# Splitting the depth of the first key projection in two halves, with the modulation chunks reordered, on one Trainium2 core

## The chip, the cores and the metric

The kernel runs on one core of one Trainium2 chip. The metric is the device time of one execution in microseconds (us); lower is better. A core has a matrix engine (TensorE, PE in the rows), a vector engine (VectorE, DVE), a scalar engine (ScalarE, ACT), GpSimd (POOL), and SyncE (SP), which here only issues transfers. Each engine has its own queue of instructions and works through it in order; the engines wait for each other, and for transfers, by semaphores. All of it is in f32. Matrix products collect in eight accumulator banks of 128 x 512 f32.

## What is computed

Two transformer blocks over 256 latent tokens and 256 context tokens of width 1024: a block with gated linear attention and a mixture of experts, then a block of two attention layers. The change touches the beginning of the first block alone. There, cut from the reference:

```python
mod = silu(c) @ w_mod + b_mod                 # 6144 values; sh1, sc1, g1, sh2, sc2, g2 = its six parts of 1024
h  = _modulate(_rmsnorm(x, norm1_g), sh1, sc1)          # y * (1 + scale) + shift
mod_c = silu(c_ctx) @ w_mod + b_mod
hc = _modulate(_rmsnorm(ctx, norm1_g), csh1, csc1)
proj = h @ w_in                               # q (512), k (512), v (1024), r (1024); the same for hc
```

## The kernel before

**Modulation.** `w_mod` is loaded in chunks of 512 columns (2 MB each), `mod0` to `mod11`. Chunks 0 and 1 hold the shift (columns 0 to 1023), chunks 2 and 3 the scale. `mod(m)` in TensorE's program (line 562) multiplies both silu vectors by a chunk into one bank, `row{m}`: 8 products. ScalarE copies that bank to SBUF (line 1316), and `mod_cols` (line 550) turns the row into columns by 4 transposes into a bank `col{m}`, one chunk later: it is left pending until the next `mod`, or until `mod_flush`. VectorE adds up the column parts and the bias (`mod_col`, lines 1860 and 1861). When all four chunks are there, `coefficients` (lines 1868 and 1869) writes the factor and the summand of each of the 8 pieces of the depth.

**Modulated input.** `X` holds 4 tiles of 128 tokens (2 latent, 2 context). ScalarE sums the squares (line 1304) and forms the reciprocal root; VectorE's `norm_rows` (line 1850) scales the tiles to `xn`. `turn` in TensorE's program (line 581) transposes `xn` for each depth piece k, 4 transposes into one bank `turn0_{k}`; ScalarE (line 1324, even k) and VectorE (line 1876, odd k) read the bank, apply coefficients and write `hT[:, k, :]`, 128 x 512, in two instructions, latent and context.

**Keys.** `project_T` (line 610) multiplies the weights of one head, 8 depth pieces, by `hT`, 128 x 512, into one bank: 8 products for each of 4 heads. A product in f32 stands in the trace as two matmul rows where 512 columns are moved, so a head is 16 rows, and `mod(m)` 16 rows. A transpose is one row.

**Order of the work.** It is written out by hand. TensorE: `mod` 0 and 1, the transposes of depth pieces 0 to 5 (their banks are held back from reuse), `mod` 2 and 3, the pending columns, the transposes of pieces 6 and 7, key heads 0 and 1, `mod(4)`, key heads 2 and 3, `mod(5)`, the queries. SyncE issues the weights in the order of the list `loads`, each into a slot of 2 MB, waiting for the last use of what lay in the slot: `mod0`, `x`, `ctx`, `mod1`, `mod2`, `mod3`, the keys' weights `k`, `mod4` (slot of `mod0`), `q` (slot of `mod1`), `mod5` (slot of `mod4`), `v0` (slot of `k`), `mod6` (slot of `mod5`) and so on. GpSimd waits for `row3` and then issues the weights of the gates and the rest of the constants (lines 2445 to 2451). `Banks.open` hands out the banks in turn; a bank is taken when its last reader has signalled.

## Time and profile before

| | |
|---|---|
| median of 3 runs | 1036.72 us (1036.17 to 1038.57) |
| span of the profiled execution | 1037.2 us |
| its own time | not listed apart from the three; the span stands for it |
| TensorE busy | 953.9 us, 92% of the span |
| VectorE, ScalarE, GpSimd busy | 370.3, 292.4 and 31.0 us |
| moved by DMA | 220.92 MB, 213 GB/s over the span |
| mean granted TensorE clock | 0.986 of full speed |

TensorE is busy for 92% of the span, as an average over stages that differ. The chain of waits tells in each stretch which engine or transfer ended last, and the timeline tells what an engine did and for what it stood idle in brackets. The granted clock is given as a share of full speed: 1.00 is 2.4 GHz, 0.50 is 1.2 GHz.

### The profile page before, as it was taken

The page shows a single profiled execution, that of the slowest core. Times are in us where ns is not written, and L with a number is a line of the kernel's source. Part 1 is how long each engine was busy: PE and PEld are TensorE (multiplying, and loading weights), DVE is VectorE, ACT ScalarE, POOL GpSimd, SP SyncE. Part 2 cuts the span into 40 slices and gives each one's busy share as a digit, 9 for nine tenths or more (in the row PEclk, how much of TensorE's full clock was granted, in tenths as well). Part 3 has the DMA queues.
Part 4 walks back from the last instruction along what each step waited for, and adds up shares of the span by engine and source line. Part 5 has one row for each costly group of instructions (what it writes and reads, how often), then busy time and mean ns, then how long its engine had stood idle before and what let it go on. Part 6 is the DMA issues. An engine that isn't in the chain of part 4 may idle for free.

```text
span 1037.2 us, 11964 instructions
## 1 busy us (share of the span) xinstructions
PE 953.9 (92%) x4352; PEld 510.3 (49%) x4353; DVE 370.3 (36%) x876; ACT 292.4 (28%) x679; POOL 31.0 (3%) x53
## 2 busy tenths in 40 slices
PE   3899989999999889878877999999999999999998
PEld 1454446546444336323322655576454545676763
DVE  1200597624361000001000350485766423246452
ACT  3210543232322000000000341467666311225330
POOL 0100200000000000000000100000000000000000
PEclk8999999999999999999988999999999999999999
DMA  9955574489569999999999512205644104342411
GB/s 351 357 206 201 97 255 162 171 299 334 212 243 326 376 397 393 397 395 397 396 398 386 191 41 71 82 1 193 213 138 108 34 8 140 112 154 82 134 30 40
DMA packets 100750, 220.92 MB, mean 213 GB/s; under 512 B 2917, under 2 KB 5273, under 8 KB 100553
## 3 DMA queue, kind: packets, MB, share of 16 engines
q1 hardware_dynamic: 95520, 208.54, 55.9%
q0 software_dynamic: 2032, 6.84, 2.5%
q10 hardware_dynamic: 3128, 4.62, 1.2%
q8 instruction: 43, 0.70, 0.3%
q14 instruction: 27, 0.21, 0.1%
HBM read 214.48 MB, written 5.51 MB: 212 GB/s over the span
## 4 chain that ended last, share of the span: by engine, by line
PE 80%; DMA 8%; ACT 4%; SPq 3%; DVE 3%; issue 2%; ACTq 0%; DVEq 0%
PE bank L596 27%; PE bank L863 9%; PE bank L610 9%; DMA arena<-in_w_up_e_dram 5%; PE bank L876 4%; PE bank L893 4%; PE bank L1047 3%; PE bank L1066 3%; PE bank L562 3%; PE bank L888 3%; PE bank L1057 3%; DMA arena<-in_gla_w_in_dram 2%; SPq L1212 2%; PE bank L792 1%; SPq L1207 1%
## 5 line engine op out<-in xcount | busy, mean ns | idle before, releaser
L596 PE MATMUL bank<-arena 128*128 128x512 f32 (+3 forms) x672 | 269.9, 559 | 1.4 <-ACT arena L1443 0.7
L596 PEld LDWEIGHTS bank<-arena 128*128 128x128 f32 x672 | 125.9, 190 | 133.7 <-issue 124.1
L863 PE MATMUL bank<-arena 128*64 128x512 f32 x512 | 120.6, 625 | 13.1 <-issue 13.1
L610 PE MATMUL bank<-arena 128*128 128x256 f32 (+1 forms) x384 | 99.4, 417 | 4.0 <-DMA arena<-in_gla_w_in_dram 2.4
L610 PEld LDWEIGHTS bank<-arena 128*128 128x128 f32 x384 | 72.0, 190 | 32.2 <-issue 21.5
L863 PEld LDWEIGHTS bank<-arena 128*64 128x64 f32 x512 | 43.3, 144 | 87.0 <-issue 86.3
L876 PE MATMUL bank<-arena,con 128*64 128x512 f32 x272 | 62.1, 597 | 9.6 <-ACT con L1535 9.0
L562 PE MATMUL bank<-arena,silu_c 128*32 128x512 f32 x384 | 49.0, 633 | 8.4 <-DMA arena<-in_w_mod_dram 6.0
L1532 ACT ACTIVATE con<-bank 128x256 f32<-128x256 f32 x16 | 6.1, 384 | 177.6 <-PE bank L863 177.6
L2164 DVE TENSOR_TENSOR con<-con,bank 128x256 f32<-128x256 f32 x16 | 6.7, 420 | 135.4 <-ACT con L1532 135.4
L1047 PE MATMUL bank<-arena 64*128 64x512 f32 (+3 forms) x160 | 47.7, 545 | 2.2 <-ACT arena L1705 2.2
L1705 ACT ACTIVATE arena<-bank,small 128x512 f32<-128x512 f32 (+1 forms) x80 | 47.9, 613 | 0.5
L1716 ACT ACTIVATE arena<-bank 128x512 f32<-128x512 f32 (+1 forms) x80 | 37.7, 515 | 23.4 <-PE bank L1057 21.9
L1057 PE MATMUL bank<-con,arena 128*128 128x128 f32 x256 | 38.1, 280 | 3.6 <-ACT arena L1705 1.8
L876 PEld LDWEIGHTS bank<-arena,con 128*64 128x64 f32 x272 | 21.5, 136 | 39.3 <-issue 39.3
L2317 DVE TENSOR_REDUCE small<-bank 128x1 f32<-128x256 f32 (+1 forms) x64 | 33.9, 554 | 18.6 <-PE bank L1047 18.1
L1057 PEld LDWEIGHTS bank<-con,arena 128*128 128x128 f32 x256 | 29.0, 142 | 19.9 <-DVE arena L2337 9.6
L2167 DVE TENSOR_TENSOR gate_rows<-bank,gate_rows 128x512 f32<-128x512 f32 x16 | 11.1, 692 | 76.0 <-PE bank L876 76.0
L2337 DVE TENSOR_SCALAR arena<-arena,small 128x512 f32<-128x512 f32 (+1 forms) x80 | 34.6, 433 | 2.8
L1860 DVE TENSOR_REDUCE mod<-bank 128x8 f32<-128x32 f32 x24 | 4.5, 187 | 76.6 <-PE bank L550 76.6
L1894 DVE TENSOR_TENSOR arena<-bank,gate_rows 128x512 f32<-128x512 f32 x12 | 8.3, 692 | 63.5 <-PE bank L596 63.5
L562 PEld LDWEIGHTS bank<-arena,silu_c 128*32 128x32 f32 x384 | 10.6, 113 | 38.4 <-issue 27.4
(351 smaller groups left out, 1067.7 us busy)
## 6 DMA issues: line engine op xcount, KB each, us to landing
arena<-in_w_gate_e_dram SPq DMA_DIRECT2D x16, 2048.0 KB, 20.0
arena<-in_w_up_e_dram SPq DMA_DIRECT2D x16, 2048.0 KB, 20.3
arena<-in_w_down_e_dram SPq DMA_DIRECT2D x16, 2048.0 KB, 19.8
arena<-in_w_mod_dram SPq DMA_DIRECT2D x12, 2048.0 KB, 11.8
arena<-in_mod_w_dram SPq DMA_DIRECT2D x12, 2048.0 KB, 8.5
arena<-in_gla_w_in_dram SPq DMA_DIRECT2D x6, 2048.0 KB, 10.8
arena<-in_ab_w_in_dram SPq DMA_DIRECT2D x6, 2048.0 KB, 16.4
arena<-in_cd_w_in_dram SPq DMA_DIRECT2D x6, 2048.0 KB, 7.8
```

The source lines that it names most:

```text
L562: mm = pe.matmul(ps[32 * j:32 * j + 32, :], silu_c[:, blk, k, :], w[:, k, :], start=(k < 4), stop=(k >= 4), tile_position=(0, 32 * j))
L596: mm = pe.matmul(ps[:, 0:n], lhs[:, k, tile * P:(tile + 1) * P], w[:, k, c0:c0 + n], start=(k == 0), stop=(k == kd_ - 1))
L610: mm = pe.matmul(ps[:, i * n:(i + 1) * n], w[:, k, c * P:(c + 1) * P], rhs[:, k, 0:n], start=(k == 0), stop=(k == KC - 1))
L863: mm = pe.matmul(up_b[64 * j:64 * j + 64, :], h[:, k, :], blocks[:, g + n:u + n + 1:u - g, :], start=(k == 0), stop=(k == KC - 1), tile_po ...
L876: mm = pe.matmul(dn_b[64 * q:64 * q + 64, :], ffT[:, kc % 2, 64 * (kc // 2):64 * (kc // 2) + 64], w2[:, kc, 512 * q:512 * q + 512], start= ...
L893: mm = pe.matmul(ps[GD * v:GD * v + GD, n * T:(n + 1) * T], w[:, k, at:at + GD], rhs[:, k, 0:T], start=(k == 0), stop=(k == KC - 1), tile_ ...
L1047: mm = pe.matmul(ps[:, 0:(hi - lo) * P], q, k, start=True, stop=True)
L1057: mm = pe.transpose(ps[:, i * P:(i + 1) * P], prob[u % 4][:, i * P:(i + 1) * P], ident)
L1705: act.activation(prob[u % 4][:, 0:(hi - lo) * P], ps[:, 0:(hi - lo) * P], ACT.Exp, bias=per_unit(at_max, u), accum_out=per_unit(at_den, u) ...
L1716: act.activation(probT[g % 2][:, j, 0:hi - lo, P * (t % 2):P * (t % 2) + P], ps[:, 0:(hi - lo) * P].rearrange("p (k t) -> p k t", t=P), AC ...
L2317: dve.tensor_reduce(per_unit(at_max, u), ps[:, 0:(hi - lo) * P], AX.X, ALU.max, negate=True)\
L2337: dve.tensor_scalar(p, p, rden, None, ALU.mult).then_inc(p_scaled, 1)
```

## The change

The modulation chunks are computed in the order 0, 2, 1, 3 (the names `mod0` to `mod3` stay with the positions, so `mod1` is now the first half of the scale). After two of them the shift and the scale of depth pieces 0 to 3 are known; `coefficients` and `turn` are split in two halves by a new semaphore `coef_first`. The keys' weights come in two transfers of 1 MB into the same slot, pieces 0 to 3 right behind `mod1`, pieces 4 to 7 behind `mod3` with a semaphore of their own. TensorE's program does the first four depth pieces of each head in `keys_part`, leaves the four accumulations open in held banks, and completes them once pieces 4 to 7 are there.

```diff
     def hold(self, names):
-        self.held = [self.at[x][0] for x in names]
+        self.held = self.held + [self.at[x][0] for x in names]
...
-        mod_chunks = [(0, c) for c in range(12)] + [(1, c) for c in range(6)] + [(2, c) for c in range(6)]
+        mod_chunks = [(0, c) for c in (0, 2, 1, 3)] + [(0, c) for c in range(4, 12)] + [(1, c) for c in range(6)] + [(2, c) for c in range(6)]
...
+            if m == 1:
+                for name, ks in (("k", slice(0, 4)), ("k_rest", slice(4, KC))):
+                    loads.append((name, [(slice(0, P), ks, cols_of(w_in, 512, 512)[:, ks, :])], 2, KC, 512))
+        loads.append(loads.pop(3))
...
-            for m in range(2):
-                mod(m)
-            turn(0, xn, range(0, 6))
-            banks.hold([f"turn0_{k}" for k in range(6)])
-            for m in range(2, 4):
-                mod(m)
+            mod(0)
+            turn(0, xn, range(0, 4))
+            mod(1)
             mod_flush()
+
+            def keys_part(h, ks):
+
+                w = weights(pe, "k")
+                if ks[0]:
+                    pe.wait_ge(k_rest_in, 16)
+                ps = banks.open(pe, f"k{h}", k_ready, h + 1) if ks[0] == 0 else banks.banks[banks.at[f"k{h}"][0]]
+                for k in ks:
+                    if h == 0:
+                        wait_turned(0, k)
+                    mm = pe.matmul(ps[:, :], w[:, k, h * P:(h + 1) * P], hT[:, k, :], start=(k == 0), stop=(k == KC - 1))
+                if ks[-1] == KC - 1:
+                    banks.filled(f"k{h}", mm)
+                    last_use["k"] = f"k{h}"
+
+            keys_part(0, range(0, 4))
+            keys_part(1, range(0, 4))
+            banks.hold(["k0", "k1"])
+            mod(2)
+            keys_part(2, range(0, 4))
+            banks.hold(["k2"])
+            mod(3)
+            turn(0, xn, range(4, 6))
+            mod_flush()
+            keys_part(3, range(0, 4))
+            banks.hold(["k3"])
+            turn(0, xn, range(6, KC))
             banks.give_back()
-            turn(0, xn, range(6, KC))
             for h in range(HG):
-                project_T(f"k{h}", "k", [h], 512, hT, k_ready, h + 1, turned=0 if h == 0 else None)
+                keys_part(h, range(4, KC))
                 if h == 1:
                     mod(4)
...
-            for m in range(4):
-                mod(m)
-            turn(0, hT, [(0, T, 0), (T, 512, 1)])
+            mod(0)
+            mod(1)
+            turn(0, hT, [(0, T, 0), (T, 512, 1)], ks=range(0, 4, 2), sem_=coef_first)
+            mod(2)
+            mod(3)
+            turn(0, hT, [(0, T, 0), (T, 512, 1)], ks=range(4, KC, 2))
...
-            for m in range(4):
-                mod_col(m)
-            dve.wait_ge(modcol_ready, 4)
-            for m in range(2):
-                coefficients(m, mod1[:, 8:16, m], mod1[:, 0:8, m], column("norm1_g"))
-            turn(0, hT, [(0, T, 0), (T, 512, 1)])
+            for half, sem_ in ((0, coef_first), (1, coef_ready)):
+                mod_col(2 * half)
+                mod_col(2 * half + 1)
+                dve.wait_ge(modcol_ready, 2 * half + 2)
+                s4 = slice(4 * half, 4 * half + 4)
+                for m in range(2):
+                    coefficients(m, mod1[:, 8 + 4 * half:12 + 4 * half, m], mod1[:, 4 * half:4 * half + 4, m],
+                                 column("norm1_g")[:, s4], s4, sem_)
+                turn(0, hT, [(0, T, 0), (T, 512, 1)], ks=range(4 * half + 1, 4 * half + 4, 2), sem_=sem_)
```

TensorE from the first modulation chunk to the last key head, before (`silu_c` operands are `mod`, `mod_rows` are `mod_cols`, `con,arena` are the transposes of `turn`, `arena` alone with 512 columns are keys, with 256 the queries):

```order
L562 MATMUL bank<-arena,silu_c 32x512 x16
L550 MATMUL bank<-con,mod_rows 128x128 x4
L581 MATMUL bank<-con,arena 128x128 x24
L562 MATMUL bank<-arena,silu_c 32x512 x8
L550 MATMUL bank<-con,mod_rows 128x128 x4
L562 MATMUL bank<-arena,silu_c 32x512 x8
L550 MATMUL bank<-con,mod_rows 128x128 x8
L581 MATMUL bank<-con,arena 128x128 x8
L610 MATMUL bank<-arena 128x512 x16
L562 MATMUL bank<-arena,silu_c 32x512 x8
L610 MATMUL bank<-arena 128x512 x16
L562 MATMUL bank<-arena,silu_c 32x512 x8
```

The same stretch of TensorE with the change:

```order
L569 MATMUL bank<-arena,silu_c 32x512 x8
L588 MATMUL bank<-con,arena 128x128 x16
L569 MATMUL bank<-arena,silu_c 32x512 x8
L557 MATMUL bank<-con,mod_rows 128x128 x8
L661 MATMUL bank<-arena 128x512 x8
L569 MATMUL bank<-arena,silu_c 32x512 x8
L661 MATMUL bank<-arena 128x512 x4
L569 MATMUL bank<-arena,silu_c 32x512 x8
L557 MATMUL bank<-con,mod_rows 128x128 x4
L588 MATMUL bank<-con,arena 128x128 x8
L557 MATMUL bank<-con,mod_rows 128x128 x4
L661 MATMUL bank<-arena 128x512 x4
```

Behind these rows come the transposes of pieces 6 and 7 and the second halves: 8 products of heads 0 and 1, `mod4`, 8 products of heads 2 and 3, `mod5`. The transposes of pieces 0 to 3 moved ahead of `mod1`; half of the key products moved ahead of and between `mod2` and `mod3`; and 8 products stand between `mod4` and `mod5`, where there were 16.

SyncE's queue from its start to the query weights, before:

```order
L1207 DMA arena<-in_w_mod_dram 128x8x512
L1222 DMA X<-in_x_dram 128x2x1024
L1223 DMA X<-in_ctx_dram 128x2x1024
L1207 DMA arena<-in_w_mod_dram 128x8x512 x3
L1207 DMA arena<-in_gla_w_in_dram 128x8x512
L1207 DMA arena<-in_w_mod_dram 128x8x512
L1207 DMA arena<-in_gla_w_in_dram 128x8x512
```

SyncE's queue with the change:

```order
L1241 DMA arena<-in_w_mod_dram 128x8x512
L1256 DMA X<-in_x_dram 128x2x1024
L1257 DMA X<-in_ctx_dram 128x2x1024
L1241 DMA arena<-in_w_mod_dram 128x8x512
L1241 DMA arena<-in_gla_w_in_dram 128x4x512
L1241 DMA arena<-in_w_mod_dram 128x8x512 x2
L1235 DMA arena<-in_gla_w_in_dram 128x4x512
L1241 DMA arena<-in_w_mod_dram 128x8x512
L1241 DMA arena<-in_gla_w_in_dram 128x8x512
```

The first half of the key weights moved ahead of two modulation chunks; the sum of bytes up to the second half's end is as before.

VectorE ahead of the first modulated tiles, before (two more pairs of `L1860` and `L1861`, for `mod0` and `mod1`, stand ahead of these rows):

```order
L1860 TENSOR_REDUCE mod<-bank 128x8
L1861 TENSOR_TENSOR mod<-mod,colv 128x8
L1860 TENSOR_REDUCE mod<-bank 128x8
L1861 TENSOR_TENSOR mod<-mod,colv 128x8
L1868 SCALAR_TENSOR_TENSOR coef<-mod,colv 128x8
L1869 COPY coef<-mod 128x8
L1868 SCALAR_TENSOR_TENSOR coef<-mod,colv 128x8
L1869 COPY coef<-mod 128x8
L1876 TENSOR_SCALAR arena<-bank,coef 128x256 x8
```

The same place with the change, from the end of the scaling of the rows:

```order
L1897 TENSOR_REDUCE mod<-bank 128x8
L1898 TENSOR_TENSOR mod<-mod,colv 128x8
L1897 TENSOR_REDUCE mod<-bank 128x8
L1898 TENSOR_TENSOR mod<-mod,colv 128x8
L1905 SCALAR_TENSOR_TENSOR coef<-mod,colv 128x4
L1906 COPY coef<-mod 128x4
L1905 SCALAR_TENSOR_TENSOR coef<-mod,colv 128x4
L1906 COPY coef<-mod 128x4
L1913 TENSOR_SCALAR arena<-bank,coef 128x256 x4
```

The coefficients moved ahead of the columns of `mod2` and `mod3`, with half as many elements each, and so did half of the tiles.

## Rows read from the trace of the kernel before

**Rows 1.** Page: span, busy time by engine, shares of the chain
```profile
span 1037.2 us, 11964 instructions
...
PE 953.9 (92%) x4352; PEld 510.3 (49%) x4353; DVE 370.3 (36%) x876; ACT 292.4 (28%) x679; POOL 31.0 (3%) x53
...
PE 80%; DMA 8%; ACT 4%; SPq 3%; DVE 3%; issue 2%; ACTq 0%; DVEq 0%
```
**Rows 2.** Chain that ended last: start us, us, what; the first 70 us
```profile
...
16.33 21.48 DMA arena<-in_gla_w_in_dram
...
37.85 14.00 PE bank L610 x32
51.85 1.85 PE bank L562 x16
53.70 13.93 PE bank L610 x32
67.64 1.85 PE bank L562 x16
```
**Rows 3.** Timeline of TensorE, 11 to 38.5 us: start us, us, what, count, idle before
```profile
...
12.81 3.26 PE L562 MATMUL bank<-arena,silu_c 128*32 128x512 f32 x16 [0.99 <-ACT silu_c L1342]
20.07 3.64 PE L562 MATMUL bank<-arena,silu_c 128*32 128x512 f32 x16 [4.00 <-DMA arena<-in_w_mod_dram]
23.65 1.12 PE L550 MATMUL bank<-con,mod_rows 128*128 128x128 f32 x4
24.55 3.40 PE L581 MATMUL bank<-con,arena 128*128 128x128 f32 x24
27.89 1.92 PE L562 MATMUL bank<-arena,silu_c 128*32 128x512 f32 x16
...
30.92 1.92 PE L562 MATMUL bank<-arena,silu_c 128*32 128x512 f32 x16 [0.52 <-DMA arena<-in_w_mod_dram]
...
33.65 0.63 PE L550 MATMUL bank<-con,mod_rows 128*128 128x128 f32 x4 [0.22 <-ACT mod_rows L1316]
34.11 1.30 PE L581 MATMUL bank<-con,arena 128*128 128x128 f32 x8
37.85 1.12 PE L610 MATMUL bank<-arena 128*128 128x512 f32 x2 [2.43 <-DMA arena<-in_gla_w_in_dram]
```
**Rows 4.** Busy us (instructions) of PE, PEld, DVE, ACT, POOL; granted clock, DMA share, GB/s
```profile
...
18.00:19.00 1.00, 0.00 (x0) 0.00 (x0) 0.21 (x1) 0.95 (x4) 0.00 (x0) 0.99 1.04 383
19.00:20.00 1.00, 0.00 (x0) 0.00 (x0) 1.00 (x2) 0.16 (x1) 0.00 (x0) 0.50 1.06 389
...
25.00:26.00 1.00, 1.00 (x7) 1.00 (x6) 0.17 (x1) 0.00 (x0) 0.00 (x0) 0.60 1.05 387
...
36.00:37.00 1.00, 0.00 (x0) 0.00 (x0) 1.00 (x4) 1.00 (x4) 1.00 (x4) 1.00 1.05 387
```
**Rows 5.** Timeline of all engines, 18 to 40 us, VectorE, ScalarE and GpSimd rows
```profile
...
18.79 2.74 DVE L1850 TENSOR_SCALAR arena<-X,rstd 128x1024 f32<-128x1024 f32 x4 [6.66 <-ACT rstd L1310]
...
32.91 0.60 ACT L1316 ACTIVATE mod_rows<-bank 128x512 f32<-128x512 f32 x1 [2.44 <-PE bank L562]
...
33.53 1.96 POOL L2446 DMA_DIRECT2D gate_a<-in_gla_w_gate_a_dram  x2 [31.29 <-PE bank L562]
...
34.31 0.19 DVE L1860 TENSOR_REDUCE mod<-bank 128x8 f32<-128x32 f32 x1 [0.46 <-PE bank L550]
...
35.52 3.76 ACT L1324 ACTIVATE arena<-bank,coef 128x256 f32<-128x256 f32 x8 [2.02 <-DVE coef L1869]
```
**Rows 6.** Timeline of SyncE's queue, 50 to 70 us
```profile
...
53.77 0.37 SPq L1207 DMA_DIRECT2D arena<-in_w_mod_dram  x1
```
**Rows 7.** A stretch of 2 us, columns as in rows 4
```profile
...
60.00:62.00 2.00, 2.00 (x6) 0.86 (x5) 0.00 (x0) 0.60 (x1) 0.00 (x0) 1.00 0.43 159
```
**Rows 8.** Chain that ended last, later pieces that are transfers
```profile
...
123.30 8.10 DMA arena<-in_w_mod_dram
...
530.17 24.05 DMA arena<-in_w_up_e_dram
```

More of the change, by code:

```diff
@@ L138, in give_back @@
         self.order += self.held
+        self.held = []
     def filled(self, name, ins):
@@ L361, in build @@
                           (0, 1, 3, 5)[m], KC, 512))
-        GLA_COLS = {"k": 512, "q": 0, "v0": 1024, "v1": 1536, "r0": 2048, "r1": 2560}
-        FRONT_LOADS = [("k", 2), (4, 0), ("q", 1), (5, 0), ("v0", 2), (6, 0), ("v1", 1), (7, 0), (8, 0), (9, 0), ("r0", 2),
+            if m == 1:
+                for name, ks in (("k", slice(0, 4)), ("k_rest", slice(4, KC))):
+                    loads.append((name, [(slice(0, P), ks, cols_of(w_in, 512, 512)[:, ks, :])], 2, KC, 512))
+        loads.append(loads.pop(3))
+        GLA_COLS = {"q": 0, "v0": 1024, "v1": 1536, "r0": 2048, "r1": 2560}
+        FRONT_LOADS = [(4, 0), ("q", 1), (5, 0), ("v0", 2), (6, 0), ("v1", 1), (7, 0), (8, 0), (9, 0), ("r0", 2),
                        (10, 0), ("r1", 1), (11, 0), (12, 2), (13, 0), (14, 2), (15, 1), ("o0", 0), ("o1", 2), (16, 1),
@@ L429, in build @@
                         fills["ab3c"] = (gates_slot, count[gates_slot])
+            if ld[0] == "k_rest":
+                continue
             s = ld[2]
@@ L444, in build @@
         early_columns = cols["ones"][0]
-        con_rest_in = sem("con_rest_in")
+        con_rest_in, k_rest_in = sem("con_rest_in"), sem("k_rest_in")
         con_in, rows_in, gains_in, small_w_in = sem("con_in"), sem("rows_in"), sem("gains_in"), sem("small_w_in")
@@ L458, in build @@
         modcol_ready = sem("mod_cols_ready")
-        coef_ready = sem("coef_ready")
+        coef_ready, coef_first = sem("coef_ready"), sem("coef_first")
         rstd_ready = sem("rstd_ready")
@@ L1202, in fill @@
                 name, parts, s, kdim, n = ld
+                if name == "k_rest":
+                    rows, ks, src = parts[0]
+                    sp.dma_start(view(slot_at(s), kdim, n)[rows, ks, :], src).then_inc(k_rest_in, 16)
+                    return
                 if in_slot[s] is not None:
@@ L1316, in mod, with turn @@
                 act.activation(mod_rows[:, m % 2, :], ps[:, :], ACT.Copy).then_inc(row_ready, 1)
-            def turn(use, dst, cs, at=0):
-                act.wait_ge(coef_ready, max(c for _, _, c in cs) + 1)
-                for k in range(0, KC, 2):
+            def turn(use, dst, cs, at=0, ks=range(0, KC, 2), sem_=coef_ready):
+                act.wait_ge(sem_, max(c for _, _, c in cs) + 1)
+                for k in ks:
                     ps = banks.wait(act, f"turn{use}_{k}")
@@ L1861, in mod_col, with coefficients, turn @@
                 dve.tensor_tensor(dst, dst, inner(bias, 2), ALU.add).then_inc(modcol_ready, 1)
-            def coefficients(u, scale, shift, gain_col):
+            def coefficients(u, scale, shift, gain_col, ks=slice(0, KC), sem_=coef_ready):
                 if gain_col is None:
-                    dve.tensor_scalar(coef[:, u, 0, :], scale, 1.0, None, ALU.add)
+                    dve.tensor_scalar(coef[:, u, 0, ks], scale, 1.0, None, ALU.add)
                 else:
-                    dve.scalar_tensor_tensor(coef[:, u, 0, :], scale, 1.0, gain_col, ALU.add, ALU.mult)
-                dve.tensor_copy(coef[:, u, 1, :], shift).then_inc(coef_ready, 1)
-            def turn(use, dst, cs, at=0):
-                dve.wait_ge(coef_ready, max(c for _, _, c in cs) + 1)
-                for k in range(1, KC, 2):
+                    dve.scalar_tensor_tensor(coef[:, u, 0, ks], scale, 1.0, gain_col, ALU.add, ALU.mult)
+                dve.tensor_copy(coef[:, u, 1, ks], shift).then_inc(sem_, 1)
+            def turn(use, dst, cs, at=0, ks=range(1, KC, 2), sem_=coef_ready):
+                dve.wait_ge(sem_, max(c for _, _, c in cs) + 1)
+                for k in ks:
                     ps = banks.wait(dve, f"turn{use}_{k}")
```

## Prediction, made before the changed kernel ran

> **What bounds the kernel now.** I read the page first: the span is 1037.2 us, TensorE is busy for 92% of it, and 80% of the chain that ended last is TensorE, 8% transfers [rows 1]. So the whole is bound by TensorE's program, and a change pays if it takes idle time out of that program, or adds some. The change touches the first 70 us, so I read the chain there: up to 37.8 us it hangs on the transfer of the key weights, and from 37.85 us it is TensorE without a gap: 14.00 us of keys, 1.85 us of `mod4`, 13.93 us of keys, and `mod5` from 67.64 us [rows 2]. Then TensorE's timeline ahead of the keys shows what waits there are: 4.00 us ahead of `mod1`, 0.52 ahead of `mod3`, 0.22 ahead of the last columns, 2.43 ahead of the first key product [rows 3]. Last the granted clock, stretch by stretch: it fell to 0.50, which is 1.2 GHz, at 19.0 us, while TensorE stood idle since 16.07, and came back to 1.00, 2.4 GHz, at 25.8 us (0.60 as a mean over 25 to 26 is 0.8 us at half) [rows 4]. The point to compare is the start of `mod5`: behind it both kernels do the same work in the same order.
>
> **What goes.** The order of the transfers is the first step. They run at 383 to 391 GB/s with every DMA engine busy [rows 4], so splitting the key weights makes nothing arrive sooner as a whole; only the order counts. Measured spacing of 2 MB: (37.81 - 20.07) / 3, from `mod1` over `mod2`, `mod3` and `k`, is 5.9 us. With the change the first half of the keys' weights lands at some 23 us, `mod2` at 29, `mod3` at 35, the second half at 38. From the walk below they are wanted at 31.1, 38.1, 43.5 and some 52 us. So all three waits for transfers and columns between 20 and 38 us go: 0.52 + 0.22 + 2.43 = 3.17 us.
>
> **What is added, walked through TensorE's new order.**
> - The transposes of pieces 0 to 3 now come ahead of `mod1`, and they want all four scaled tiles: VectorE ends at 18.79 + 2.74 = 21.53 us [rows 5], so TensorE starts at 21.6 instead of 20.07. That is 1.5 us more idle time.
> - 16 transposes: the 24 of before took 3.40 us from 24.55 [rows 3], 1.25 us of it at half clock and 2.15 at full [rows 4], so one costs (1.25 / 2 + 2.15) / 24 = 0.116 us at full and 0.23 at half clock. 16 x 0.23 = 3.7 us, to 25.3 us.
> - `mod1` costs 3.64 us at half clock and 1.92 at full [rows 3]. If the clock rises at 25.8 us again, 0.5 us of it is at half (14% of the work), and 0.86 x 1.92 = 1.65 us at full: 27.45 us.
> - The columns of `mod1` wait for ScalarE's copy. The same step of before, from the end of `mod3` at 32.84 to the start of its columns at 33.65, took 0.81 us, and the columns 0.63 [rows 3, 5]. The columns of `mod0` fill 0.5 us of that. So the flush ends at 28.9 us, with 0.3 us idle.
> - Then TensorE has nothing to do until the first tile of `hT` is there. From the end of the last columns, 34.28, to the first `turn` instruction on ScalarE, 35.52, it was 1.24 us [rows 3, 5]; VectorE has the same count of small instructions now. A tile takes two of the eight instructions that made up 3.76 us, 0.94 us [rows 5]. 28.9 + 1.24 + 0.94 = 31.1 us: a new wait of 2.2 us, which before lay beneath the wait for the key weights.
> - From 31.1 us TensorE is without a gap. Until `mod5` it does all the key products, 27.93 us; `mod2`, `mod3` and `mod4`, 3 x 1.85 [rows 2]; two groups of columns, 2 x 0.5; 16 transposes, 1.85. Sum 36.3 us, so `mod5`'s turn comes at 67.4 us, against 67.6. Opening four accumulations and completing them later adds no instruction; I price it at nothing, since the banks that they need are read long before. The copies of the heads take 0.60 us each, as the row copies do [rows 5], each beneath 3.5 us of the next products.
> - The coefficients of the second half and tiles 4 and 5 lie beneath 3.5 us of head 3's first half: 1.24 + 0.94 = 2.2 us. Tiles 6 and 7 lie beneath two products, 1.75 us against 0.94.
>
> **What is queued behind.** `mod5` goes into `mod4`'s slot, so SyncE issues it when `mod4` has been read. Before, that was at 53.77 us [rows 6], and 13.93 us of keys hid it. Now `mod4` ends 7.0 us (half of 13.93) ahead of 67.4, at 60.4, and `mod5` is issued at 60.5. A transfer of that size with the queue empty took 8.10 us from issue to the product that waits for it, at 123.30 us [rows 8]. So `mod5` starts at 68.6 us: a second new wait, 1.1 us. The lower bound of that price is 0: the DMA engines were done with the old `mod5` in 60 to 62 us (busy for 0.43 of 2 us, so at 60.9) [rows 7], 7.1 us after the issue. I take 8.10, since TensorE waits for the signal. The next loads (`v0` into the keys' slot, `mod6`) move with the keys' end and have over 13 us of cover. GpSimd's gate weights hung on the fourth modulation product, 33.53 us [rows 5]; that goes to some 45.5 us, and their first reader stands behind all the queries: no cost.
>
> **The sum.** `mod5` starts at 68.6 us instead of 67.6: 1.0 us later. Checked by waits: +1.5 +0.3 +2.2 +1.1 - 3.17 = +1.9, less the work at half clock, 4.2 us instead of 5.7, of which half is lost: -0.75. That gives +1.2; I take +1.1. Later waits don't swallow it: the transfers on the chain further on, at 123.30 us and in the experts at 530.17 us [rows 8], are issued when TensorE has freed a slot, so they shift as a whole. Against the profiled execution, 1037.2 us, the sum is 1038.3; the median of the runs is 1036.72, 0.5 below that span, so the prediction for the median is 1036.72 + 1.1 = **1037.8 us**, no difference that a measurement of this kernel shows (0.2%, 2.1 us).
>
> **A rule weighed.** In the trace the clock fell during an idle time of 4.00 us, and did not fall during one of 2.43 us: 1.00 in 36 to 37 us [rows 3, 4]. So I let the new gap of 2.2 us, 28.9 to 31.1, cost its length and no more. The Trainium skill, page "TensorE: Matmul & The Clock Gate", section "HAM oscillation — how this bites in real kernels", says that a wait for data between bursts of matmuls can put the engine back to its lower clock, so that each burst starts cold. By that the gap would also cost speed behind it, which is the third rival; the row of 2.43 us speaks against it.
>
> **Rivals.**
> 1. *The clock rises too late (slower).* TensorE starts 1.5 us later, and with transposes. If the clock is still at half when `mod1` runs, `mod1` lasts from 25.3 to 28.95, its columns run from 29.8 to 30.9 (1.12 us at half clock [rows 3]), and the first key product comes at 33.1 us: 2.0 us later than in the walk. 1036.7 + 1.1 + 2.0 = 1039.8 us. For it: before, the clock needed until 25.8 us although work began at 20.07. Against it: TensorE would be without a gap from 21.6 to 25.8. It decides at one point, whether the clock is up by some 26 us. Chance 0.20.
> 2. *The new waits are hidden (faster).* If the first tiles were ready when the columns end, and `mod5` landed when wanted, 2.2 + 1.1 us go: 1034.5 us. It would take a shorter path from columns to tile than 34.28 to 36.46, and nothing in the change shortens it. Chance 0.12.
> 3. *The clock falls again in the gap ahead of the keys (slower).* In the stretch at half clock of before, 5.7 us of work lost 2.85. The same again gives 1040.6 us. Chance 0.06.
> 4. *Only the landing of `mod5` is hidden* (7.1 us instead of 8.1): 1036.7 us, no difference. Chance 0.10.
> 5. *The change does not do what it says:* if the second half of the key weights still gated the keys. It lands at 38 and is wanted at 52 us, so 14 us of cover; no chance of its own.
>
> **How the numbers follow.** My forecast, a shift of +1.1 us, has 0.52. It is 1.0 us short of the bound of "slower", so I give 0.08 of its chance to that side. Faster: rival 2, 0.12. Within 0.2%: 0.44 + 0.10 = 0.54. Slower: 0.20 + 0.06 + 0.08 = 0.34. The range goes from 1035.0, next to rival 2's time, to 1040.0, just past rival 1's.
>
> **What would show it.** Right: TensorE's first transposes start at 21.6 us, the clock rises near 25.8, the first key product runs at 31.1 with the wait put down to VectorE's or ScalarE's tile, no wait for a transfer until `mod5`, and there one of about 1 us. Wrong, and in which step: key products before 30 us (the column path); a wait for `in_gla_w_in` or for `mod2` or `mod3` ahead of 60 us (the order of the transfers); a clock of 0.50 behind 26 us (rival 1), or a second fall (rival 3); a gap inside the key products (banks or tiles late); a difference behind `mod5` that is not the shift (then a later wait swallowed or added to it).

## The result and the profile after

| | before | changed |
|---|---|---|
| median of the runs taken together | 1037.46 us (5 runs) | 1041.02 us (5 runs, 1039.70 to 1041.88) |
| ratio | | 1.0032, 95% interval 1.0021 to 1.0043 |
| span of the profiled execution | 1037.2 us | 1038.7 us |
| device time of that execution | not known | 1040.51 us |

The changed kernel is slower by 3.3 us by the ratio. The forecast was 1037.8 us, no difference, with a range up to 1040.0. Note the last two rows: an execution's device time is 1.8 us above its span (1040.51 against 1038.7, and the same within 0.1 us in every other execution with both numbers). So the first profiled execution of before, at a span of 1037.2, stood for an estimated 1039.0 us (1037.2 + 1.8), 1.5 above the median of its kernel. The two profiled spans differ by 1.5 us only, the medians by 3.6.

The page of the profile after has the same shape as [rows 1]; the whole is still TensorE's program.

```profile
span 1038.7 us, 11977 instructions
...
PE 954.3 (92%) x4352; PEld 511.9 (49%) x4353; DVE 370.6 (36%) x880; ACT 292.5 (28%) x679; POOL 31.0 (3%) x53
...
PE 80%; DMA 7%; ACT 4%; DVE 3%; issue 2%; SPq 2%; ACTq 0%; DVEq 0%
...
```

TensorE's timeline after, against [rows 3]: start us, us, what, count, idle time before it.

```profile
...
21.73 3.67 PE L588 MATMUL bank<-con,arena 128*128 128x128 f32 x16 [5.46 <-DVE arena L1887]
25.34 2.25 PE L569 MATMUL bank<-arena,silu_c 128*32 128x512 f32 x16
27.52 1.45 PE L557 MATMUL bank<-con,mod_rows 128*128 128x128 f32 x8
31.02 7.10 PE L661 MATMUL bank<-arena 128*128 128x512 f32 x16 [2.05 <-ACT arena L1358]
38.06 1.92 PE L569 MATMUL bank<-arena,silu_c 128*32 128x512 f32 x16
39.91 3.70 PE L661 MATMUL bank<-arena 128*128 128x512 f32 x8
43.54 1.92 PE L569 MATMUL bank<-arena,silu_c 128*32 128x512 f32 x16
...
47.20 3.60 PE L661 MATMUL bank<-arena 128*128 128x512 f32 x8
...
51.51 7.03 PE L661 MATMUL bank<-arena 128*128 128x512 f32 x16
58.47 1.92 PE L569 MATMUL bank<-arena,silu_c 128*32 128x512 f32 x16
60.33 7.13 PE L661 MATMUL bank<-arena 128*128 128x512 f32 x16
68.40 1.93 PE L569 MATMUL bank<-arena,silu_c 128*32 128x512 f32 x16 [0.94 <-DMA arena<-in_w_mod_dram]
...
```

The waits of 0.52 and 2.43 us for transfers and that of 0.22 us for the copy of a row are gone. The reader sees instead 5.46 us of idle time ahead of the first transposes (`L588`), 2.05 ahead of the first key product (`L661`), put down to ScalarE's tile, and 0.94 ahead of `mod5` (68.40), put down to the transfer. Here are the granted clock (last column but two) around its rise, against [rows 4], then VectorE's end of the scaling and first tile, against [rows 5], and SyncE's issue of `mod5`, against [rows 6]:

```profile
...
19.00:20.00 1.00, 0.00 (x0) 0.00 (x0) 1.00 (x2) 0.32 (x1) 0.00 (x0) 0.61 1.05 387
...
25.00:26.00 1.00, 1.00 (x6) 0.21 (x9) 0.00 (x0) 0.00 (x0) 0.00 (x0) 0.50 1.05 387
26.00:27.00 1.00, 1.00 (x16) 0.24 (x8) 0.00 (x0) 0.00 (x0) 0.00 (x0) 0.97 1.04 383
...
```

```profile
...
18.94 2.74 DVE L1887 TENSOR_SCALAR arena<-X,rstd 128x1024 f32<-128x1024 f32 x4 [6.66 <-ACT rstd L1344]
...
29.86 1.90 DVE L1913 TENSOR_SCALAR arena<-bank,coef 128x256 f32<-128x256 f32 x4
```

```profile
...
60.46 0.37 SPq L1241 DMA_DIRECT2D arena<-in_w_mod_dram  x1
...
```

Step by step, the walk through the changed order came out:

| | forecast | measured |
|---|---|---|
| first transposes | 21.6 us | 21.73 |
| their end, start of `mod1` | 25.3 | 25.34 |
| clock back at 1.00 | 25.8 | 26.1 (0.97 as a mean over 26 to 27) |
| end of `mod1`, of its columns | 27.45, 28.9 | 27.6, 29.0 |
| first key product | 31.1 | 31.02 |
| issue of `mod5` | 60.5 | 60.46 |
| wait ahead of it, its start | 1.1, 68.6 | 0.94, 68.40 |

So what was wrong has to be sought in what this was subtracted from, or behind `mod5`. From the start of `mod5` to the end of the span it was 969.6 us before and 970.3 after.

### The profile page after: what moved, and what is told of

It reads as the page before. It is cut to its first block, busy times and chain, and to the rows that moved or that the text cites. A ratio compares the mean times of both kernels' runs of the same rounds, so it can differ in the third digit from the quotient of the medians.

```text
span 1038.7 us, 11977 instructions
## 1 busy us (share of the span) xinstructions
PE 954.3 (92%) x4352; PEld 511.9 (49%) x4353; DVE 370.6 (36%) x880; ACT 292.5 (28%) x679; POOL 31.0 (3%) x53
## 4 chain that ended last, share of the span: by engine, by line
PE 80%; DMA 7%; ACT 4%; DVE 3%; issue 2%; SPq 2%; ACTq 0%; DVEq 0%
PE bank L603 27%; PE bank L893 9%; PE bank L617 6%; DMA arena<-in_w_up_e_dram 5%; PE bank L906 4%; PE bank L923 4%; PE bank L569 3%; PE bank L1077 3%; PE bank L1096 3%; PE bank L918 3%; PE bank L1087 3%; PE bank L661 2%; SPq L1246 2%; DMA arena<-in_w_mod_dram 2%; PE bank L822 1%
## 5 line engine op out<-in xcount | busy, mean ns | idle before, releaser
L603 PEld LDWEIGHTS bank<-arena 128*128 128x128 f32 x672 | 125.9, 190 | 133.7 <-issue 124.1
L617 PE MATMUL bank<-arena 128*128 128x256 f32 x320 | 71.4, 381 | 1.5 <-ACT arena L1742 1.5
L617 PEld LDWEIGHTS bank<-arena 128*128 128x128 f32 x320 | 60.0, 190 | 14.3 <-issue 6.5
L661 PE MATMUL bank<-arena 128*128 128x512 f32 x64 | 28.6, 597 | 2.1 <-ACT arena L1358 2.1
```

What stands on the lines that cost most here:

```text
L603: mm = pe.matmul(ps[:, 0:n], lhs[:, k, tile * P:(tile + 1) * P], w[:, k, c0:c0 + n], start=(k == 0), stop=(k == kd_ - 1))
L617: mm = pe.matmul(ps[:, i * n:(i + 1) * n], w[:, k, c * P:(c + 1) * P], rhs[:, k, 0:n], start=(k == 0), stop=(k == KC - 1))
L661: mm = pe.matmul(ps[:, :], w[:, k, h * P:(h + 1) * P], hT[:, k, :], start=(k == 0), stop=(k == KC - 1))
```

## Experiments

Below, "head" is the start of `mod5` in a profile and "rest" is its span less the head. Ratios are against runs of the kernel before on the same chip; their intervals are of 95%. A profile shows one execution, a ratio rests on 5 to 12 of the version.

### Both kernels again

The two kernels were run again without an edit, to see in several profiles what the first 70 us are in each.

> The kernel before, unchanged, for a second profile and more spans. In the first profile of it mod5 starts at 67.56 us and 969.6 us follow; its span, 1037.2 us, stands above what the medians suggest. Theory H (the measured 3.3 us between the kernels arise ahead of mod5, through the clock): the head is always the landing of the key weights at 37.8 us, so mod5 starts at 67.3 to 67.8 us again, and the spans of other runs are spread through the part behind it. Theory L (the first profile caught a late landing of the key weights or a slow tail of the kernel before): mod5 starts earlier than 67 us, or the part behind it is 1 us or more below 969.6. Ratio to before 1.000 by either.

> The kernel before, unchanged, a third profile. The key weights landed at 37.81 us in the first profile and at 36.20 in the second, where mod1 to mod3 landed alike (5.42 us apart). Theory (the first profile caught a late landing, the tiles' path sets the start otherwise): landing at 36.2 to 36.4 us, first key product at 36.6, mod5 at 66.3. Rival (both landings are as common): 37.8 and 67.5 again.

> The kernel before, unchanged, a fourth profile. The key weights landed at 37.8, 36.2 and 36.4 us in the first three; if 37.8 is the rarer case, mod5 starts at 66.2 to 66.5 us again. The part behind mod5 was 969.6 to 970.3 us in all three, where the median of the runs, less 1.8 us and 66.4, leaves 969.1.

> The kernel before, unchanged, a fifth profile. mod5 at 66.2 to 66.5 us if the late key weights are the rarer case (67.6 if not); the part behind it was 969.6, 970.3, 970.0 and 969.9 us, where the median of the runs leaves 969.1. A value of 969 or less says that the profiles only sampled its upper half.

> The changed kernel, unchanged, for a second profile. Its first profile has the clock up at 26.0 us, the first key product at 31.02, mod5 at 68.40, and 970.3 us behind it. Theory H: in other executions the clock rises later, and mod5 starts at up to 70.4 us. Theory L: mod5 starts at 68.2 to 68.7 us again, since nothing in the head waits for something that varies, and the ratio of 1.003 comes from the kernel before. Ratio 1.003 by either.

> The changed kernel, unchanged, a third profile. If what lies ahead of mod5 varies only through the clock's rise (26.0 and 26.2 us in the first two profiles, mod5 at 68.40 and 68.62), mod5 starts between 68.3 and 70.4 us and the excess over 68.4 is that of the first key product over 31.0.

> The changed kernel, unchanged, a fourth profile. mod5 started at 68.40, 68.62 and 69.36 us with the clock up at 26.0, 26.2 and 26.9; a value in 68.3 to 70.4 again, and the sum of head and rest as in the walk: 970 us behind mod5.

> The changed kernel, unchanged, a fifth profile. mod5 started at 68.40, 68.62, 69.36 and 69.71 us; the last had the clock at 0.50 from 31.8 to 35.2 us and the first 16 key rows at 8.80 us instead of 7.10. If late rise and second fall make the difference beyond the walk, each further profile shows one of the three patterns, with mod5 at 68.4 to 68.6 (neither), up to 69.4 or more (late rise) or 69.7 or more (fall).

> The changed kernel, unchanged, a sixth profile, as the fifth. The part behind mod5 was 970.3, 969.1, 969.7 and 968.0 us; a mean of the two new ones near 969.5 says that nothing behind mod5 is slower by itself.

| | key weights landed | first key product | head | rest |
|---|---|---|---|---|
| before, first profile | 37.81 us | 37.85 | 67.56 | 969.6 |
| before, four more | 36.20, 36.38, 36.24, 36.40 | 36.60, 36.77, 36.63, 36.80 | 66.28, 66.45, 66.32, 66.48 | 970.3, 970.0, 969.9, 970.2 |
| changed, six | both halves by 36.6 | 31.02, 31.22, 31.95, 30.62, 30.85, 31.60 | 68.40, 68.62, 69.36, 69.71, 68.16, 69.06 | 970.3, 969.1, 969.7, 968.0, 969.7, 969.2 |

In 12 more runs the kernel before took 1037.63 us (median; ratio 1.0007, 0.9998 to 1.0016), in 5 more the changed kernel took 1040.08 us (1.0039, 1.0026 to 1.0051); the runs of the kernel before beside them have a median of 1037.10 us.

The first profile of before was not typical. TensorE's timeline of the fourth one, against [rows 3]:

```profile
...
20.03 3.28 PE L562 MATMUL bank<-arena,silu_c 128*32 128x512 f32 x16 [3.69 <-DMA arena<-in_w_mod_dram]
...
30.87 1.92 PE L562 MATMUL bank<-arena,silu_c 128*32 128x512 f32 x16 [1.62 <-DMA arena<-in_w_mod_dram]
...
33.60 0.63 PE L550 MATMUL bank<-con,mod_rows 128*128 128x128 f32 x4 [0.22 <-ACT mod_rows L1316]
...
36.63 13.97 PE L610 MATMUL bank<-arena 128*128 128x512 f32 x32 [1.27 <-ACT arena L1324]
...
66.32 1.92 PE L562 MATMUL bank<-arena,silu_c 128*32 128x512 f32 x16
...
```

and the granted clock in it, against [rows 4]: it read 0.50 from 20.5 to 23.9 us only (0.73 and 0.57 as means over these two slices, 0.50 between them), where in the first profile it read so from 19.0 to 25.8.

```profile
...
20.00:21.00 1.00, 0.97 (x8) 0.37 (x12) 1.00 (x3) 0.00 (x0) 0.00 (x0) 0.73 1.04 383
...
23.00:24.00 1.00, 1.00 (x8) 0.76 (x5) 0.00 (x0) 0.60 (x1) 0.00 (x0) 0.57 1.05 387
...
```

The wait ahead of the first key product is 1.27 us instead of 2.43, and it is put down to ScalarE's tile: the key weights are there, and the path columns, coefficients, tile sets the start. The wait ahead of `mod3` is longer for it, 1.62 us instead of 0.52, since TensorE was done sooner with the work ahead of it. `mod1`, `mod2` and `mod3` landed 5.42 us apart in these profiles. In the first one the key weights came 6.94 us behind `mod3`, and 5.41 and 5.42 in the two others that record both landings. `mod4`, behind them in the queue, landed at 48.42 in the first and at 47.80 to 48.58 in the four others: the queue lost nothing that shows, one load was finished late. Why is open. The same lateness of 1.5 us met another load in a version below: `mod3` at 32.36 us, and there the key weights behind it came late as well, at 37.78.

The fourth profile of the changed kernel showed what the third rival named. The granted clock in it:

```profile
...
29.00:30.00 1.00, 0.00 (x0) 0.00 (x0) 0.93 (x7) 0.54 (x2) 0.00 (x0) 1.00 1.04 385
31.00:32.00 1.00, 1.00 (x3) 0.38 (x2) 0.36 (x1) 0.39 (x1) 0.00 (x0) 0.89 1.04 383
...
33.00:34.00 1.00, 1.00 (x3) 0.45 (x2) 0.00 (x0) 0.00 (x0) 0.00 (x0) 0.50 1.06 391
...
35.00:36.00 1.00, 1.00 (x3) 0.43 (x3) 0.00 (x0) 0.00 (x0) 0.00 (x0) 0.90 1.06 387
...
```

and its first key products, and `mod5`:

```profile
...
30.62 8.80 PE L661 MATMUL bank<-arena 128*128 128x512 f32 x16 [2.05 <-ACT arena L1358]
...
69.71 1.92 PE L569 MATMUL bank<-arena,silu_c 128*32 128x512 f32 x16 [0.95 <-DMA arena<-in_w_mod_dram]
...
```

The clock fell at 31.8 us (0.89 as a mean over 31 to 32), behind the gap of 2.05 us, and stayed at 1.2 GHz until 35.2. The first 16 key rows took 8.80 us instead of 7.10. So a gap of 2 us in this place costs its length in five profiles of six, and 1.7 us more in one. The Trainium skill, page "TensorE: Matmul & The Clock Gate", section "HAM oscillation — how this bites in real kernels", describes a fall of the clock in a wait for data between two bursts of matmuls, so that the next burst starts cold; the trace agrees in this execution (1.00 in 29 to 30 us, 0.50 in 33 to 34, the wait being for ScalarE's tile) and not in the other five. The rise varies as well: by the same reading it came at 26.1, 26.4, 27.8 and 26.8 us in the profiles with heads of 68.40, 68.62, 69.36 and 69.06, and in the two others `mod1` ran from its start, at 25.3 and 25.5 us, at the full pace of 1.92 us. The late ones are the first rival in part (the expectations above give the second and third of these times somewhat early).

### The transposes behind mod1

```diff
             mod(0)
-            turn(0, xn, range(0, 4))
             mod(1)
             mod_flush()
+            turn(0, xn, range(0, 4))
```

> The changed kernel with the transposes of pieces 0 to 3 behind mod1 and its columns instead of ahead of mod1. My walk: mod1 starts at 20.1 again and ends at 23.8, its columns at 25.6, the transposes at 27.6, the first key product at 28.0 instead of 31.0, mod5 at 65.4 instead of 68.4 with the same wait of 1 us in front of it. 3.0 us below the changed kernel, so some 1038 us, ratio to before 1.000. Rival (the late start of the transposes costs nothing, since the chain goes through the coefficients anyway): under 1 us below the changed kernel, ratio 1.002 to 1.003.

Measured 1035.08 us, ratio 0.9985 (0.9976 to 0.9994): 5.0 us below the median of the changed kernel beside it, 2.0 below that of the kernel before (1.6 by the ratio, 0.6 to 2.5 by its interval).

```profile
...
20.28 3.64 PE L569 MATMUL bank<-arena,silu_c 128*32 128x512 f32 x16 [3.55 <-DMA arena<-in_w_mod_dram]
23.85 1.44 PE L557 MATMUL bank<-con,mod_rows 128*128 128x128 f32 x8
25.13 1.91 PE L588 MATMUL bank<-con,arena 128*128 128x128 f32 x16
27.34 7.11 PE L661 MATMUL bank<-arena 128*128 128x512 f32 x16 [0.31 <-ACT arena L1358]
...
64.69 1.92 PE L569 MATMUL bank<-arena,silu_c 128*32 128x512 f32 x16 [0.90 <-DMA arena<-in_w_mod_dram]
...
```

`mod1` starts when its chunk has landed, the transposes fill the time that the copy and the coefficients need, and the wait ahead of the keys is 0.31 us. The head is 64.69 us, 3.9 below the 68.62 of the changed kernel beside it, where 3.0 were expected: the first key product came 0.7 us earlier than forecast, since columns and transposes behind `mod1` ran at the full pace (1.44 and 1.91 us), and the changed kernel was 0.2 us later than its first profile. The rival, that the place of the transposes costs nothing, fell. The late start of TensorE is not all of it: the place of the transposes also decides whether the chain of columns, coefficients and tile is covered.

### mod4 earlier, and later in the kernel before

In the changed kernel, and the same in ScalarE's program:

```diff
                 keys_part(h, range(4, KC))
-                if h == 1:
+                if h == 0:
                     mod(4)
```

> The changed kernel with mod4 behind the first head's second half instead of the second's, so that 12 products instead of 8 stand between mod4 and mod5. My step: the wait for the transfer ahead of mod5, 0.94 us in the profile, goes, mod5 starts at 67.5 us, and the time falls by 0.9 us to some 1040 us (ratio 1.002). Rival (that wait is only moved to the next transfer): mod5 starts earlier but mod6 or the queries wait, and the time stays at 1041.

Measured 1038.07 us, ratio 1.0013 (1.0004 to 1.0022).

```profile
...
54.98 1.92 PE L569 MATMUL bank<-arena,silu_c 128*32 128x512 f32 x16
56.84 10.57 PE L661 MATMUL bank<-arena 128*128 128x512 f32 x24
67.33 1.92 PE L569 MATMUL bank<-arena,silu_c 128*32 128x512 f32 x16
...
```

The wait is gone and `mod5` starts at 67.33 instead of 68.62 us, of which 0.25 is an earlier start of everything. The wait did not come back ahead of `mod6`, which starts 16.26 us behind `mod5` in every profile. By the medians it brought 2.0 us, twice of what the head shows; but with five runs of the changed kernel beside it the intervals of the two ratios leave anything from 0.4 to 4.9 us, and the profile is of the fastest of its eleven executions (1036.93 us). The mirror of it, in the kernel before:

```diff
                 project_T(f"k{h}", "k", [h], 512, hT, k_ready, h + 1, turned=0 if h == 0 else None)
-                if h == 1:
+                if h == 2:
                     mod(4)
```

> The kernel before with mod4 behind the third key head instead of the second, so that 8 products instead of 16 stand between mod4 and mod5, as in the changed kernel. By the walk it costs the wait for the landing alone: mod5 at 66.3 + 1.0 = 67.3 us (or 68.5 if the key weights land late again), ratio 1.001. If something else hangs on mod4's place (the version with it one head earlier fell by 2.0 us where 1.1 was in the head), it costs 2 us, ratio 1.002, and the part behind mod5 is 1 us longer than 970.

Measured 1039.57 us, ratio 1.0023 (1.0013 to 1.0032).

```profile
...
57.49 1.93 PE L562 MATMUL bank<-arena,silu_c 128*32 128x512 f32 x16
59.34 7.13 PE L610 MATMUL bank<-arena 128*128 128x512 f32 x16
67.54 1.92 PE L562 MATMUL bank<-arena,silu_c 128*32 128x512 f32 x16 [1.06 <-DMA arena<-in_w_mod_dram]
...
```

The same wait, 1.06 us, appears in the kernel before as soon as 8 products stand where 16 were: that is the queue effect of the forecast by itself. The runs show 2.1 us by the medians and 2.4 by the ratio (1.3 to 3.3), the head 1.1, and the rest in its profile was 968.6 us, shorter than the kernel before's, not longer. So the second half of the expectation came out in the time and not in the profile. That profile shows the fastest of its eleven executions (1037.89 us), so it can't tell where the runs' other 1 us lies.

### Both edits

> The changed kernel with both edits: the transposes of pieces 0 to 3 behind mod1 and its columns, and mod4 one head earlier. If the two prices are independent, the first key product comes at 27.3 us, mod5 at 63.8 with no wait ahead of it, 0.9 us below the version with the transposes alone (64.69), and the time is 1033.8 to 1034.2 us, ratio to before 0.997. Rival (the late mod5 was a cover for the next load): mod5 early, but a new wait ahead of mod6 or the queries, ratio 0.9985 again.

Measured 1035.51 us, ratio 0.9982 (0.9972 to 0.9991).

```profile
...
27.48 7.10 PE L661 MATMUL bank<-arena 128*128 128x512 f32 x16 [0.30 <-ACT arena L1358]
...
63.85 1.92 PE L569 MATMUL bank<-arena,silu_c 128*32 128x512 f32 x16
...
```

The head fell as expected, by 0.84 us, to 63.85 us with no wait ahead of `mod5`. The time did not reach the 1033.8 to 1034.2 us expected; the ratio is that of the version with the transposes alone, 0.9985, but each has an interval of some 0.9 us to either side, so a gain of 0.84 us is neither shown nor excluded. The rest was 969.6 us in this profile and 968.6 in that one. The rival had named a wait ahead of `mod6`, which is not there: `mod6` starts 16.26 us behind `mod5` here too. Stage by stage the two profiles differ most in the experts, from the start of their first to that of their last gate or up product: 262.0 us against 260.3. That stretch took 259.9 to 262.1 us in all versions.

### TensorE kept busy ahead of the transposes

In the changed kernel (32 transposes) and in the kernel before (24, ahead of `mod(1)`), into a bank that is not read:

```diff
             mod(0)
+            for _ in range(32):
+                pe.transpose(banks.banks[6][:, 0:P], ident, ident)
             turn(0, xn, range(0, 4))
```

> The changed kernel with 32 transposes of the identity into a bank that is not read, between mod0 and the transposes of pieces 0 to 3, so that TensorE is not idle from 16.3 to 21.7 us. If the lower clock costs what the walk says (16 transposes 3.67 us instead of 1.85, mod1 2.3 instead of 1.9), the first key product comes at 29.0 us instead of 31.1, mod5 at 66.3, and the time falls by 2.1 us or a little more, to some 1038.5 us or less, ratio 1.001; the spread of the runs narrows if the moment of the clock's rise makes it. Rival (the clock is not what costs): the time stays above 1040.

> The kernel before with 24 transposes of the identity into a bank that is not read between mod0 and mod1. Its first key product waits for mod3's landing at 30.8 us, the columns and the tiles (36.5), or for the key weights (36.2 or later), none of which a faster mod1 moves. Expected: first key product at 36.5 us as before, ratio 0.999 to 1.001. Rival (the early clock matters for this kernel too): 1 to 2 us faster, ratio 0.998 or less.

The changed kernel with it: 1039.43 us, ratio 1.0019 (1.0008 to 1.0029).

```profile
...
21.54 1.97 PE L588 MATMUL bank<-con,arena 128*128 128x128 f32 x16 [0.86 <-DVE arena L1889]
...
28.78 7.11 PE L663 MATMUL bank<-arena 128*128 128x512 f32 x16 [2.05 <-ACT arena L1360]
...
66.89 1.92 PE L569 MATMUL bank<-arena,silu_c 128*32 128x512 f32 x16 [1.68 <-DMA arena<-in_w_mod_dram]
...
```

The 16 transposes took 1.97 us instead of 3.67, `mod1` 1.92, and the first key product came at 28.78, 2.2 us earlier than in the first profile, 0.2 of it by an earlier start of the transposes: the price of the lower clock is some 2 us, as in the walk. Of it 0.7 went again into a longer wait ahead of `mod5`, 1.68 us, whose landing took 8.64 us from its issue instead of 7.90. The ratio is 1.0019 after 1.0032 and 1.0039, lower by 1.3 to 2.1 us; its interval overlaps both. The time missed the 1038.5 us expected by 0.9. And the spread of the runs, 1037.62 to 1041.78 us, did not narrow, which speaks against the moment of the clock's rise as what spreads them.

The kernel before with it was slower: 1040.14 us, ratio 1.002 (1.0009 to 1.003), where I had expected no effect, and the rival a gain. Its profile is of the slowest of its eleven executions, 1042.33 us.

```profile
...
20.06 1.92 PE L562 MATMUL bank<-arena,silu_c 128*32 128x512 f32 x16 [0.40 <-DMA arena<-in_w_mod_dram]
...
25.49 1.92 PE L562 MATMUL bank<-arena,silu_c 128*32 128x512 f32 x16 [0.30 <-DMA arena<-in_w_mod_dram]
...
32.40 3.64 PE L562 MATMUL bank<-arena,silu_c 128*32 128x512 f32 x16 [4.39 <-DMA arena<-in_w_mod_dram]
35.97 1.97 PE L550 MATMUL bank<-con,mod_rows 128*128 128x128 f32 x8
...
40.00 13.97 PE L610 MATMUL bank<-arena 128*128 128x512 f32 x32 [0.92 <-ACT arena L1326]
...
```

`mod1`, the columns and the transposes ran at the full clock, and TensorE was done with `mod2` at 27.4 us instead of 29.8. It then waited for `mod3`, and the saved time became one long gap: 4.39 us here (`mod3` landed late, at 32.36; with the usual 30.9 it would be 3). The clock fell at 31.3 us, and `mod3` took 3.64 us, its columns 1.97. In this execution, then, work made faster ahead of a fixed landing gave the time to the gap, and in the gap the clock fell. The gap of 3 us that stands without the late landing was seen in no profile, so whether this is what makes the median 2.1 us slower is not shown.

### A delay by itself

```diff
                 ps = banks.open(pe, f"row{m}", row_ready, m + 1)
+                if m == 5:
+                    for _ in range(24):
+                        pe.transpose(ps[:, 0:P], ident, ident)
```

> The kernel before with 24 transposes of the identity into mod5's own bank ahead of its products, so that all behind is 2.6 to 2.8 us later and nothing else changes. If a delay ahead of mod5 passes through as a whole, the time rises by 2.7 us, ratio 1.0026. If the part behind it grows with the delay (the changed kernel's runs leave some 0.9 us that its first 70 us do not show), it rises by 3.5 us or more, ratio 1.0034; if a later wait swallows some of it, by 2 us or less.

Measured 1041.55 us against 1036.80, ratio 1.0036 (1.0022 to 1.0049), for 2.7 us of transposes. The point value is that of a rest that grows, but the interval, 2.3 to 5.1 us, holds the plain 2.7, and five runs from 1039.78 to 1044.37 do not tell them apart. It is inconclusive on that. What it excludes is that a later wait swallows 0.7 us or more of the delay, as its third case had it. Its profile, of the slowest of the five (1044.37 us), caught the worst start of before: key weights at 37.85 us, a gap of 2.44 us ahead of them, the clock at 0.50 behind it, and the first 32 key rows at 15.70 us instead of 14.00.

```profile
...
37.89 15.70 PE L613 MATMUL bank<-arena 128*128 128x512 f32 x32 [2.44 <-DMA arena<-in_gla_w_in_dram]
...
```

```profile
...
39.00:41.00 2.00, 2.00 (x4) 0.92 (x3) 0.27 (x1) 0.32 (x1) 0.00 (x0) 0.50 1.06 212
...
```

## Why the prediction was wrong

**The baseline: "`mod5` starts at 68.6 us instead of 67.6".** This is the step that failed, in its second number. The 67.6 us hold the wait of 2.43 us ahead of the first key product, and that was the wait of one execution, in which the key weights landed 1.5 us late. In four other profiles of before nobody waits for the key weights, the wait is 1.26 or 1.27 us, and `mod5` starts at 66.3 to 66.5 us, whereas the changed kernel does not depend on that landing. Against these the walk's 68.6 us is a shift of 2.2 us, not 1.0.

The check by waits did not catch it, because two of its terms were of that one execution. In the fourth profile the waits are 1.62 + 0.22 + 1.27 = 3.11 us, nearly the same 3.17. But TensorE worked at the lower clock for 3.4 us there, not for 5.7, so the 0.75 us subtracted for the changed kernel's shorter stretch at half clock (4.2 us, measured 4.3) was not there to be had: (4.3 - 3.4) / 2 adds 0.45 instead. Together that is the 1.2 us by which the 67.56 us stood too late. A sign that was there to be read: I took 5.9 us as the spacing of the loads, an average over `mod2`, `mod3` and `k`. The waits in [rows 3] put `mod1` at 20.07 and `mod3` at 30.92, 5.42 us apart for each load, which leaves 6.9 for `k`.

**From the span to the median.** I wrote that the median lies 0.5 us below the profiled span, as if they were one measure. The device time is 1.8 us above the span, so the profiled execution lay some 1.5 us above its median, another sign that it was a late one. With 66.4 us as the head of before and the five runs' median, the same walk gives 1037.4 + 2.2 = 1039.6 us, slower by 0.2%. Of the 3.2 us between forecast and measurement 0.7 is thus the median of before (1036.72 of three runs, 1037.46 of five), 1.1 its head, and 1.4 remain.

**The walk.** Transposes at 21.6, `mod1` at the lower clock for its first part, the flush, the new wait of 2.2 us (2.05), the stretch without a gap (36.4 us, forecast 36.3), the late issue of `mod5` and its wait (0.94 against 1.1) came out in the first profile; the waits stood in all six. The experiments price them apart: 3.9 us of head for the place of the transposes, and 1.0 and 1.1 for the place of `mod4`, in the one kernel and the other. The lower clock under the transposes and `mod1` costs some 2 us by itself, as the version kept busy shows; that is not a part to be added to the 3.9, where `mod1` ran at the lower clock too.

**Costs at nothing.** Opening four accumulations early cost 0.1 us at most: the stretch from 31.02 us on, with 7.10 + 3.70 + 3.60 us for the first halves and 7.03 + 7.13 for the second, took 36.4 us for the 36.3 of the walk. The two transfers for the keys arrived by 22.7 and 36.3 us and nobody waited. GpSimd's loads moved to 46.16 us and nobody waited for them.

**The rivals.** The second, hidden new waits, did not happen, nor did the fourth: `mod5` landed 7.8 to 8.0 us behind its issue in the six profiles, not 7.1. The first happened in part: the clock rose up to 2 us later than I had it, and `mod1` took 3.02 us in that profile, never the whole 3.64 that I priced; in two profiles it rose earlier than I had it. The third, a second fall, which I gave 0.06, came in one of six profiles, for 1.7 us instead of 2.8. They belong in the mean: six heads of the changed kernel have a mean of 68.9 us, five of before 66.6, a difference of 2.3 us. I treated them as other outcomes of the change; they are outcomes of a single execution, and a median holds a share of each.

**What stays open.** The heads account for 2.3 us, the ratio says 3.3 (2.2 to 4.5 by its interval), and the second one, 1.0039, says 4.0 (2.7 to 5.3). The missing 1 us or more did not show behind `mod5`: the rest is 969.3 us in the mean of six profiles after, 970.0 in the mean of five before, so that whole profiled executions differ by 1.6 us only. They are no fair sample of the runs. The five of before took 1038.0 to 1039.0 us, all above the median of the 82 executions of that kernel that ran beside the versions, 1037.3; the six of the changed kernel took 1039.4 to 1040.9, where its ten runs have a median of 1040.8.

Rests from 967.8 to 970.9 us occur over all versions. From the end of the last gate or up product to the end of the span all eighteen profiles agree within 0.1 us (471.3 to 471.4), so what varies lies ahead of that. Small shifts of the head came out in the runs at twice their size (`mod4` early and late) or not to be seen (both edits), each time within what the intervals allow or close to it. A random sample of the rest, or a dependence of it on the moment at which it begins, would both do that; the delay by itself did not decide it. One lead was not followed up, the clock behind `mod5`: every profile shows further stretches at 0.50 there. Of those 82 executions of before, the 16 with a mean granted clock of 0.992 took 1036.1 to 1037.3 us (mean 1036.5), the 27 with 0.988 took 1036.4 to 1039.4 (mean 1037.8). None of the five profiles of before is of the first kind (0.986 to 0.990), and none of the 14 executions of the changed kernel is. This goes with the difference; that it makes it is not shown.

## What to carry to other kernels

Before a wait for a transfer is booked as a gain, read the landings one by one: where equal loads come equally spaced and one is late, take a second profile, since that wait may be of the execution and not of the kernel, as it was here against four others, and the path that stands next behind it, here columns, coefficients and tile, is then the bound. When work is moved ahead of a wait, look for the chain that this wait had covered, and place independent work (here the transposes, between the columns and the first tile) so that it covers it: the same change with one line moved is 5 us faster than as made, and some 2 us (0.6 to 2.5) faster than the kernel before. And count the work between the last use of a slot and the first use of what is loaded into it: halving it from 14 to 7 us turned a hidden load of 2 MB, 7.9 us from issue to landing, into a wait of 1 us.

## What the runs showed of the hardware

A gap of 2.05 us on TensorE left its clock alone in seven executions (five of the changed kernel, two of its versions); in one the clock fell 1.2 us behind the gap and stood at 1.2 GHz from 31.8 to 35.2 us. In the kernel before, a gap of 2.43 us left it alone, and at the end of one of 2.44 us it fell, with the first 32 key rows at 15.70 us instead of 14.00.

In these traces the clock column is no guide ahead of its first change. Over `mod0` it reads 1.00 in every profile while `mod0` took 3.26 to 3.64 us, where 1.92 is the full pace; in the second profile of before, and with the transposes behind `mod1`, it reads 1.00 over `mod1` too, which took 3.64 us. There the durations tell, not the column.

One load of 2 MB among equal ones landed 1.5 us late in some executions, with the load behind it on time in the first profile of before (`mod4` at 48.42) and late too in another (key weights at 37.78 behind `mod3` at 32.36).
